# Rotary key kept in two zero-padded copies, so that each score product uses 128 rows

## The diff under test

The key is kept in two tiles: `KPE0` has it in rows 0 to 63 and zeros below, `KPO0` has zeros in rows 0 to 63 and the key in rows 64 to 127. Each rotary score product now takes all 128 rows of `QP` (both heads' queries) and of one key tile. The key sums and the copy of the cached key are made in halves, and two zero fills are added.

```diff
-    KP = area("KP", [P, KEYS], 56832)
+    KP = [area("KPE0", [P, KEYS], 56832), area("KPO0", [P, KEYS], 41280)]
...
-            last = nc.tensor.transpose(ps[0:rows, t, 256:256 + ROPE], KP[0:ROPE, c:c + rows], ID[0:ROPE, 0:ROPE])
+            last = nc.tensor.transpose(ps[0:rows, t, 256:256 + ROPE], KP[0][0:ROPE, c:c + rows], ID[0:ROPE, 0:ROPE])
...
-                    po = 64 * (h % 2)
                     out = ps[:, bank, t * 256:(t + 1) * 256]
                     nc.tensor.matmul(out, QN[:, h, q], KN[:, h, 0:TP], start=True, stop=False)
-                    last = nc.tensor.matmul(out, QP[po:po + 64, h // 2, q], KP[po:po + 64, 0:TP], start=False,
-                                            stop=True)
+                    last = nc.tensor.matmul(out, QP[:, h // 2, q], KP[h % 2][:, 0:TP], start=False, stop=True)
...
-                    po = 64 * (hh % 2)
                     out = ps[32 * j:32 * j + 32, bank, 0:PAST + TS]
                     nc.tensor.matmul(out, QN[:, hh, TP:T], KN[:, hh, TP:KEYS], start=True, stop=False)
-                    last = nc.tensor.matmul(out, QP[po:po + 64, hh // 2, TP:T], KP[po:po + 64, TP:KEYS],
-                                            start=False, stop=True)
+                    last = nc.tensor.matmul(out, QP[:, hh // 2, TP:T], KP[hh % 2][:, TP:KEYS], start=False, stop=True)
...
-        A(KP[:, TP:TP + PAST], ps[:, 6, 2 * P:3 * P], ACT.Copy).then_inc(sem("pastT_out"), 1)
+        for h in range(2):
+            half = slice(64 * h, 64 * h + 64)
+            last = A(KP[h][half, TP:TP + PAST], ps[half, 6, 2 * P:3 * P], ACT.Copy)
+        last.then_inc(sem("pastT_out"), 1)
...
+        V.memset(KP[0][64:P, :], 0.0)
+        V.memset(KP[1][0:64, :], 0.0)
         V.memset(CKT[:, :, KEYS:512], 0.0).then_inc(sem("ck_zero"), 1)
...
-        V.tensor_tensor(KP[:, 0:TP], KPE[:, 0:TP], RS[:, 0:TP], ALU.add).then_inc(sem("roped"), 1)
-        V.tensor_tensor(KP[:, TP + PAST:KEYS], KPE[:, TP:T], RS[:, TP:T], ALU.add).then_inc(sem("roped"), 1)
+        for h in range(2):
+            half = slice(64 * h, 64 * h + 64)
+            V.tensor_tensor(KP[h][half, 0:TP], KPE[half, 0:TP], RS[half, 0:TP], ALU.add)
+            V.tensor_tensor(KP[h][half, TP + PAST:KEYS], KPE[half, TP:T], RS[half, TP:T], ALU.add
+                            ).then_inc(sem("roped"), 1)
```

## The computation

```python
s = jnp.einsum('bqhc,bkc->bhqk', ql, ckv) + jnp.einsum('bqhr,bkr->bhqk', qp, kpe)
s = s.astype(F32) * scale
s = jnp.where(mask[None, None], s, -jnp.inf)
p = jax.nn.softmax(s, axis=-1).astype(ckv.dtype)
return jnp.einsum('bhqk,bkc->bqhc', p, ckv)
```

## Baseline

| what | value |
|---|---|
| median time of 3 runs | 3116.43 us (3115.01 to 3126.3) |
| span of the profiled execution | 3119.3 us |
| PE busy, whole span | 3036.5 us (97%) |
| DVE busy, whole span | 1907.7 us (61%) |
| lines 217 to 219, share of the chain that ended last | 72% |
| line 585 (rotary score product, prompt), records, 602 to 641 us | 32, mean 623 ns |
| line 584 (nope score product, prompt), records | 32, mean 601 ns |
| lines 592 and 593 (sample scores), records | 16 and 16, mean 311 and 308 ns |
| line 1432 (zero fill of 128x192) | 0.22 us |

### Profiler output for the unedited kernel

One profiled execution on the slowest core, in us unless ns is written; L12 is line 12 of the kernel. 1 busy time (PEld: TensorE's weight loads), 2 busy tenths in 40 slices (PEclk: granted clock), 3 DMA queues, 4 the chain that ended last, 5 costly groups with the idle time before them and its releaser, 6 DMA issues.

```text
span 3119.3 us, 47921 instructions
## 1 busy us (share of the span) xinstructions
PE 3036.5 (97%) x20530; PEld 2862.2 (92%) x20530; DVE 1907.7 (61%) x1485; ACT 413.1 (13%) x763; POOL 92.4 (3%) x64
## 2 busy tenths in 40 slices
PE   8999999899999999999999998999999999999998
PEld 6888899689989899999999996898999999999997
DVE  5666667646635766555565668744676555566565
ACT  2000003310220211000110003311031100011001
POOL 0000000100000000000000001000000000000000
PEclk9999999889999999999999999999999999999999
DMA  6666654234344355555555552453445555555542
GB/s 240 223 218 212 225 179 109 99 111 158 126 144 135 120 163 161 164 168 166 162 161 162 161 166 78 152 162 122 148 135 161 163 167 167 161 163 162 163 160 71
DMA packets 432693, 489.03 MB, mean 157 GB/s; under 512 B 16802, under 2 KB 388280, under 8 KB 431224
## 3 DMA queue, kind: packets, MB, share of 16 engines
q1 hardware_dynamic: 421344, 453.01, 46.0%
q0 software_dynamic: 4432, 18.15, 1.7%
q10 hardware_dynamic: 6836, 16.73, 1.5%
HBM read 476.47 MB, written 11.40 MB: 156 GB/s over the span
## 4 chain that ended last, share of the span: by engine, by line
PE 90%; DVE 7%; ACT 1%; DMA 1%; issue 1%; DVEq 0%; ACTq 0%
PE ps L217 24%; PE ps L219 24%; PE ps L218 24%; PE ps L370 4%; PE ps L371 4%; PE ps L372 4%; DVE WL L1336 2%; DVE X L1575 1%; PE ps L433 1%; PE ps L713 1%; PE ps L689 1%; DVE XL L1570 1%; DVE WH L1334 1%; PE ps L585 1%; PE ps L680 0%
## 5 line engine op out<-in xcount | busy, mean ns | idle before, releaser
L217 PE MATMUL ps<-XH,WH 128*128 128x288 f32 x3760 | 1117.3, 297 | 27.6 <-DVE XL L1341 11.8
L219 PE MATMUL ps<-XH,WL 128*128 128x288 f32 x3760 | 1111.5, 296 | 0.0
L218 PE MATMUL ps<-XL,WH 128*128 128x288 f32 x3760 | 1111.0, 295 | 0.0
L1334 DVE CAST WH<-RAW 128x2048 fp32r<-128x2048 f32 x433 | 535.5, 1237 | 837.6 <-PE ps L219 718.3
L1336 DVE TENSOR_TENSOR WL<-RAW,WH 128x2048 fp32r<-128x2048 f32 x433 | 1020.8, 2358 | 14.9
L217 PEld LDWEIGHTS ps<-XH,WH 128*128 128x128 f32 x3760 | 708.1, 188 | 37.0 <-issue 16.7
L218 PEld LDWEIGHTS ps<-XL,WH 128*128 128x128 f32 x3760 | 708.3, 188 | 0.2
L219 PEld LDWEIGHTS ps<-XH,WL 128*128 128x128 f32 x3760 | 708.3, 188 | 0.0
L217 PE MATMUL ps<-HH,WH 128*128 128x288 f32 x2048 | 604.7, 295 | 1.7 <-DVE WL L1336 1.7
L219 PE MATMUL ps<-HH,WL 128*128 128x288 f32 x2048 | 604.3, 295 | 0.0
L218 PE MATMUL ps<-HL,WH 128*128 128x288 f32 x2048 | 603.9, 295 | 0.0
(11 more groups left out here) (252 smaller groups left out, 1514.1 us busy)
## 6 DMA issues: line engine op xcount, KB each, us to landing
RAW<-in_mlp_up SPq DMA_DIRECT2D x128, 1024.0 KB, 5.4
RAW<-in_mlp_down SPq DMA_DIRECT2D x128, 1024.0 KB, 5.3
RAW<-in_xa_wk SPq DMA_DIRECT2D x32, 1024.0 KB, 5.1
RAW<-in_xa_wv SPq DMA_DIRECT2D x32, 1024.0 KB, 5.1
RAW<-in_xa_wq SPq DMA_DIRECT2D x32, 1024.0 KB, 5.4
RAW<-in_xa_wo SPq DMA_DIRECT2D x32, 1024.0 KB, 5.3
RAW<-in_w_in SPq DMA_DIRECT2D x22, 1024.0 KB, 5.3
RAW<-in_w_out SPq DMA_DIRECT2D x16, 1024.0 KB, 5.3
```

The source lines that it names most:

```text
L217: nc.tensor.matmul(out, wh, xh, start=start, stop=False)
L218: nc.tensor.matmul(out, wh, xl, start=False, stop=False)
L219: return nc.tensor.matmul(out, wl, xh, start=False, stop=stop)
L1334: V.tensor_copy(WH[:, h, :], RAW[:, s, :]).then_inc(split_hi, 1)
```

## Timing with the edit

Change in run time: -0.61%.

The changed kernel takes 3098.45 us (median of 4 runs, 3095.88 to 3101.97); the kernel before took 3116.35 us beside it. The ratio is 0.9939, 95% interval 0.9928 to 0.9951: 17.9 us between the medians. The profiled execution of before was one of its longer ones (span 3119.3 us), that of after has a span of 3096.5 us, so differences between the two traces (22.8 us of span) come out larger than those between medians.

What follows compares the result with a forecast made beforehand. TensorE was taken as the limit in the score stage: 8.5 us of switches plus 1 to 2 for sample products, less 0.5 and about 1 on VectorE, net about 9 from 3119: 3106.5 us, range 3099 to 3113.

Steps and rivals of the forecast that it cites:

- the sample heads: Score stage, sixteen sample products 160 columns wide: padding saves about 0.12 us each, 1 to 2 us.
- what the delay is: Score products on TensorE: a row-count change costs 0.30 us at half clock, 0.20 at full; zero rows stream free.
- The forecast's own reason: Score products on TensorE: the next weight load is not hidden when the row count changes.
- the clock's term: Score stage, TensorE at 0.5 for some 31 us: denser products may restore full clock sooner, up to 4 us more.
- VectorE's two terms: Softmax steps take back some 0.5 us at full clock; zero fills and extra key sums before the weight split, about 1.
- prompt delays: Score stage: 21 half-clock switches at 0.30 us and 11 full-clock ones at 0.20 removed, 8.5 us.

## Afterwards

### Why the prediction was right in direction and wrong in size

**The main cause.** Padding removes the change between 128-row and 64-row products on TensorE. That gives 17.9 us, which single runs split in three. About 9 come with the clock, which the changes had kept at 0.5 and which is now back 3 us after the first score product instead of up to 31: three extra products that kept the clock at 1.0, with no padding and every delay in place, gave 9.2 us; padding only the first two of eight prompt heads, which brings the clock back at about 603.5 us, gave 8.7, some 2 of them for the delays of these heads. About 5 come from the delays of the other prompt products at full clock (padding all eight heads instead of two took the kernel from 3107.96 to 3102.62 us, though the stage in the two traces differs by 2.5 us only). About 4 come from the sample heads (3102.62 to 3098.45 us, with 3.9 us between the stages in the traces). The parts are differences of medians; the first two are good to two or three microseconds, the third to one or two.

**Right: what the delay is.** The forecast put 0.30 us at half clock and 0.20 at full on each change of row count, and held that the zero rows stream for nothing. Both held for the products: padded ones take 0.85 or 0.43 us, where they took 1.15 or 0.63 after a change. For the transposes behind each head's last product, which the forecast counted at the same price, it was 0.10 us at full clock (0.59 before, 0.49 after). That the change and not the 64 rows is at fault is shown by the run that ordered a head's products nope, rotary, rotary, nope without padding: its two 64-row products in a row took 1.06 us at full clock, one delay and not two. The Trainium skill, "TensorEngine Tiling (Array Packing)", section Tiling Modes, says that changing the tiling mode drains the engine; the traces agree, with 0.20 us at full clock as the price for a 256-column fp32 product here. The forecast's own reason was that the next weight load is not hidden after a change. TensorE's timeline of before, in the half-clock part, shows that too (PEld is the load; 584 is a 128-row product behind others of 128 rows, 585 the 64-row one behind it):

```profile
622.32 0.76 PEld L584 LDWEIGHTS ps<-KN,QN 128*128 128x128 f32 x2
622.75 1.06 PE L584 MATMUL ps<-KN,QN 128*128 128x256 f32 x2
623.74 0.50 PEld L585 LDWEIGHTS ps<-KP,QP 64*128 64x128 f32 x2 [0.65 <-issue]
623.74 1.22 PE L585 MATMUL ps<-KP,QP 64*128 64x256 f32 x2
```

Behind its like a product's load starts 0.43 us ahead of it; after a change the load starts only with it. Whether the late load is itself the cost or follows from the draining, no run here tells.

**Wrong: the clock's term.** This is the step that failed first of all. The forecast's "denser products may bring it back sooner (up to 4 us more)" was too small by half: the clock gave about 9. The forecast took the low clock as a background that might end some time earlier, valued the delays inside it at 0.30 us each, and made the result 9 us. The runs show the delays as what kept the clock low: with all of them in place it stayed at 0.50 for 31 us in the trace of before, though the records show TensorE busy 5.00 of 5.00 us, and for 21 us with only the sample heads padded; with half of the changes of row count gone it was back after 14 us, and with the first two heads free of them after 3. Held up by extra products alone, with every delay in place, the clock was worth 9.2 us. The terms also don't add: once the clock is back early, the delays that were counted at 0.30 us are worth 0.20. At full clock padding takes a head's unit from 3.77 to 3.08 us, so that all eight heads are worth an estimated 5.5 us, and not the 8.5 of the forecast.

**Wrong: the sample heads.** The forecast gave the sixteen sample products "about 0.12 each, 1 to 2 us", and so kept them one after another. With one row count, products in different column groups run side by side: the sixteen records of a unit lie within 0.8 us instead of 3.1, and the two units give about 4 us (the kernel with all prompt heads padded and the sample heads as before took 3102.62 us, with these padded too 3098.45). The Trainium skill, "TensorEngine Tiling (Array Packing)", section Tiling Modes, says that different tiles operate independently, and the trace of the changed kernel agrees; no line of the profile before showed it, as the row count changed at every product there.

**VectorE's two terms: one too low, one too high.** VectorE's softmax steps were to take back 0.5 us; in the changed kernel TensorE waits 2.3 us for its normalised rows, in three waits. The forecast also subtracted 1 us for the added VectorE work ahead of the weight split; it was hidden, since the split was done 0.3 us before the value products began, and ScalarE's copy of the last key released those in both kernels.

With the clock at 9, prompt delays at 5 and sample heads at 4, the sum is 18 us; the prediction's net was 9 to 10, and 3098.45 us lies 0.55 us below its range. That it lies so near is in part luck: the clock and the sample heads gave more than their terms, and the prompt delays some 3 us less than theirs.

### What to carry to other kernels

When TensorE's records are busy without a gap but the granted clock reads 0.5 for tens of microseconds, look for small delays between the products, and value a fix at the clock it gives back and not only at the delays. Products of 64 and 128 rows that alternate are such a case: padding the short ones with zero rows cost no TensorE time here, and ordering alike shapes together gave part of the gain without extra memory (5.6 us of 17.9, for the prompt heads). The changed kernel still has such a place: the sample units' weighted sums alternate products of 128 and 32 rows, and take 5.1 us in all (632.34 to 637.39); no run here tells what the changes cost there. A price read in a stretch of low clock must not be added to the gain of leaving that stretch.

### What the runs showed of the hardware that was not expected

- TensorE stayed at the lower of its two levels (1.2 of 2.4 GHz) for 31 us while its records left no gap; it had fallen after waits of 0.7 and 1.15 us around a handful of short transposes. In another run with the same prompt products it came back after 21 us. With products put into these waits it did not fall at the start of the scores at all.
- With only the first two prompt heads padded it was back at about 603.5 us, 3.2 us after the first score product, and changes of row count afterwards, each with 0.63 us instead of 0.43, did not bring it down again within the scores. In the trace of before, however, it fell at about 656 us with TensorE busy without a gap, amid the weighted sums that alternate 128 and 32 rows; what brought it down there was not tested.
- Sample products of 128 rows by 32 columns in four column groups started 10 to 20 ns apart (sixteen records within 0.8 us), whereas with alternating row counts the products ran one after another, 0.39 us each.
- VectorE's operations on 64 rows took as long as on 128 (0.41 against 0.42 us for 256 columns), so making both halves separately doubled that work.
